# A decoder layer with a mixture of experts: an added weight area, a transposed key/value store, and moved and unread products in the front and the router

### What does this kernel compute?

```python
h = rmsnorm(x, g_mix);  z = h @ w_in            # 68 tiles of 128 columns: q, k, x, v, gates
b_lru = (rglru(causal_conv(xr)) * gelu(gr)) @ w_br_lru
q, k = partial_rope(rmsnorm(q), pos), partial_rope(rmsnorm(k), pos)
att, kv_new = attend(q, k, v)                   # prompt: banded and dilated; samples: over a cache
b_att = att @ w_br_att
x = x + (sigmoid(g_lru) * b_lru + sigmoid(g_att) * b_att) @ w_out
hf = rmsnorm(x, g_ffn)
x = x + moe(hf)                                 # softmax router, top 4 of 32 experts, clamped SwiGLU
x = x + sigmoid(rmsnorm(x, g_ple) @ w_ple_gate) * (ple @ w_ple)
return x, kv_new, conv_new, h_new
```

### Which lines change?

- A further SBUF area, `extra`, of 2 MB takes part 5 of expert 0. It is loaded before the wait on the last output projection; the rotation of the other areas moves by one place. Several small tiles are joined to make room, and the scratch for GpSimd's DMA descriptors is set to 1024.
- Keys and values of all tokens are stored as they lie, features on partitions, with one transfer each (`kvT`), and are put in order on the host. Only the 8 samples' new rows (96 by 128 for all heads) are still transposed, and are stored by 12 small transfers each for keys and values. The values of the prompt are still transposed for the attention. Semaphores are merged.
- At the start, TensorE runs five products of a constant, and the sum of squares uses a constant written by GpSimd, so that it needs no loaded constant. `cst` is waited for after the first four product tiles.
- The softmax of the sample scores and the load of the sigmoid's table come earlier on ScalarE, and on VectorE two multiplications of the recurrence come later.
- In the router the transposes of the last 8 rows of x move behind the rank products, and five products that nobody reads are run: two while the sum of squares is awaited, one after the transposes, and two around the gather of expert 0. The stores of the small outputs are split in two.
- At the end, the second half of w_ple_gate doesn't wait for the gate product of the last expert.

```diff
--- before.py
+++ after.py
...
@@ -255,18 +254,20 @@
...
         Z = Zb[:, :].rearrange("p (n t) -> p n t", t=T)
-        cst = sb("cst", [P, NCST])
+        misc = sb("misc", [P, NCST + 772 + T + 46 + 2])
+        cst = misc[:, 0:NCST]
+        small = misc[:, NCST:NCST + 772 + T]
+        sm = misc[:, NCST + 772 + T:NCST + 772 + T + 46]
         feat = sb("feat", [P, KT, NFEAT])
-        gqk = sb("gqk", [P, 2])
+        gqk = misc[:, NCST + 772 + T + 46:NCST + 772 + T + 48]
         HL = sb("HL", [P, 2 * KT * T])
...
         attT = sb("attT", [P, HPG, T])
-        sm = sb("sm", [P, 64])
-        nsp = sb("nsp", [P, 6, KT])
-        small = sb("small", [P, 772 + T])
+        extra = sb("extra", [P, 4096])
         pvrows = small[:, 0:128]
+        nsp = small[:, 0:6 * KT].rearrange("p (a k) -> p a k", a=6)
         prod = small[:, 128:224]
...
@@ -353,7 +354,7 @@
...
-            return slots[(6 * r + s - 1) % DEPTH]
+            return slots[(6 * r + s - 2) % DEPTH]
@@ -365,9 +366,9 @@
...
-            return full[(6 * r + s - 1) % DEPTH]
-        wpg = [slots[s].rearrange("p (k n) -> p k n", k=4) for s in (0, 1)]
+            return full[(6 * r + s - 2) % DEPTH]
+        wpg = [w.rearrange("p (k n) -> p k n", k=4) for w in (extra[:, :], slots[6])]
@@ -395,6 +396,10 @@
...
+        ones0 = attT[:, 0, 0:P]
+        warm = attT[:, 0, 0:2 * P]
+        eps0 = attT[:, 1, 0:1]
...
@@ -495,8 +500,7 @@
...
             sp.wait_ge(S.at_pv, 8)
-            sp.wait_ge(S.tk_out, 16 * KV_STORES)
-            sp.wait_ge(S.vt_out, 16 * KV_STORES)
+            sp.wait_ge(S.row_out, 16 * 2 * NHEAD)
             half(a["w_out"], 4, wout[1], S.wout_in)
@@ -515,7 +519,8 @@
...
             sp.wait_ge(S.lru_y, 1)
-            general(1, 1)
+            sp.wait_ge(S.kv_out, 32)
+            general(1, 2)
             sp.wait_ge(S.bl_mm, KT)
@@ -528,9 +533,10 @@
...
             sp.dma_start(pT, a["pT"]).then_inc(S.wpl_in, 16)
+            sp.dma_start(extra[:, :], weights(0, 5)).then_inc(S.extra_in, 16)
             sp.wait_ge(S.wo_mm, KT)
-            general(0, 5)
             general(1, 0)
+            general(1, 1)
@@ -538,11 +544,11 @@
...
             sp.wait_ge(S.lg_mm, 2)
-            general(1, 2)
-            for i in range(9, 13):
-                sp.wait_ge(used[i - 9], 1)
+            general(1, 3)
+            for i in range(10, 14):
+                sp.wait_ge(used[i - 10], 1)
                 general(i // 6, i % 6)
-            load(2, 2, 2, first=1)
+            load(2, 2, 2, first=2)
             load(3, 3, 3)
@@ -562,15 +568,14 @@
...
                 half(a["w_ple_gate"], 0, wpg[0], S.wpg_in)
-                sp.wait_ge(S.g0_mm, E)
                 half(a["w_ple_gate"], 4, wpg[1], S.wpg_in)
...
                 sp.wait_ge(S.kv_copy, 16 * (NS + 1) * NG)
-                sp.wait_ge(S.conv_out, 48)
-                sp.wait_ge(S.h_out, 32)
+                sp.wait_ge(S.conv_out, 96)
+                sp.wait_ge(S.h_out, 64)
...
@@ -601,6 +606,9 @@
...
+            pe.wait_ge(S.ones_ok, 2)
+            for _ in range(5):
+                mm(PS[:, 5, 0:2 * P], ones0, warm, start=True, stop=True)
             w = ring[:, 0, :].rearrange("p (t k n) -> p t k n", t=4, k=KT)
@@ -610,8 +618,8 @@
...
                 if t == 0:
-                    pe.wait_ge(S.cst_in, 16)
                     sum_sq(4, hT, 1)
+            pe.wait_ge(S.cst_in, 16)
             pe.wait_ge(S.h_ok, 1)
...
@@ -648,24 +656,30 @@
...
-            def token_rows(kv):
-                z0 = (ZK, ZV)[kv]
-                n = 9 * kv
-                for b, (t0, nt) in enumerate(BLK):
+            def sample_rows(kv, bank, at):
+                pe.wait_ge(S.new_ok, 2 * kv + 1)
+                nc.tensor.transpose(PS[0:96, bank, at:at + P], newcols[kv], ident).then_inc(S.row_mm, 1)
+            def value_rows():
+                n = 0
+                for b, (t0, nt) in enumerate(BLK[0:2]):
                     for g in range(NG):
-                        if n % 9 >= 3:
+                        if n >= 3:
                             pe.wait_ge(S.tk_ev, n - 2)
+                        else:
+                            pe.wait_ge(S.gate_ev, 14 + n)
                         for h in range(HPG):
-                            last = nc.tensor.transpose(PS[0:nt, 4 + n % 3, h * P:(h + 1) * P],
-                                                       Z[:, z0 + g * HPG + h, t0:t0 + nt], ident)
+                            last = nc.tensor.transpose(PS[:, 4 + (n + 1) % 3, h * P:(h + 1) * P],
+                                                       Z[:, ZV + g * HPG + h, t0:t0 + nt], ident)
                         last.then_inc(S.tk_mm, 1)
...
                 pe.wait_ge(S.conv_done, 1)
-                pe.wait_ge(S.tk_ev, 9)
+                pe.wait_ge(S.new_ok, 2)
                 for j in range(KT):
...
@@ -732,12 +746,12 @@
...
             pe.wait_ge(S.roped, 2)
-            token_rows(0)
+            pe.wait_ge(S.qkn_ev, 14)
+            sample_rows(0, 4, 0)
             z_tiles(40, 44)
...
             pe.wait_ge(S.z_evac, ZV + NHEAD)
-            pe.wait_ge(S.gate_ev, 16)
-            token_rows(1)
+            value_rows()
...
@@ -763,8 +777,11 @@
...
                 weigh(it)
+                if it == 0:
+                    pe.wait_ge(S.sb_ev, 1)
+                    sample_rows(1, 7, P)
                 if it == 1:
-                    pe.wait_ge(S.sb_ev, 1)
+                    pe.wait_ge(S.new_ok, 4)
                 if it in (1, 3, 5):
@@ -803,6 +820,9 @@
...
                     last.then_inc(S.wo_mm, 1)
+                if m == KT + 1:
+                    for _ in range(2):
+                        mm(PS[:, 2, 0:T], ones, hT[:, 0, :], start=True, stop=True)
                 if m in (5, KT + 1):
@@ -819,6 +839,11 @@
...
+            def idle_product(n):
+                for _ in range(n):
+                    mm(PS[:, 2, 0:T], ones, xc[:, 0, :], start=True, stop=True)
@@ -831,7 +856,7 @@
...
             pe.wait_ge(S.rms_ok, 2)
-            for b in range(3):
+            for b in range(2):
                 rows_of_x(b)
@@ -854,6 +879,9 @@
...
             mm(PS[:, 0, 3 * E:4 * E], ones, sums[:, 2 * E:3 * E], start=True, stop=True).then_inc(S.rk_mm, 1)
+            rows_of_x(2)
+            pe.wait_ge(S.ht_ev, 1)
+            idle_product(1)
@@ -862,7 +890,8 @@
...
                 early = isinstance(n, int) and n == 0 and slot < 4
-                w = (slots[slot] if early else place(r, slot)).rearrange("p (k n) -> p k n", k=4)
+                whole = isinstance(n, int) and n == 0 and slot == 5
+                w = (slots[slot] if early else extra[:, :] if whole else place(r, slot)).rearrange("p (k n) -> p k n", k=4)
                 f = slot % 2 * CAP
@@ -930,8 +959,10 @@
...
                     pe.wait_ge(S.w_part, 48)
+                elif isinstance(n, int) and n == 0:
+                    pe.wait_ge(S.extra_in, 16)
                 else:
-                    pe.wait_ge(arrival(r, s), 16 * (3 * q + (6 * r + s - 1) // DEPTH + 1))
+                    pe.wait_ge(arrival(r, s), 16 * (3 * q + (6 * r + s - 2) // DEPTH + 1))
@@ -1071,7 +1104,7 @@
...
-            act.wait_ge(S.cst_in, 16)
+            act.wait_ge(S.ones_ok, 2)
             root(1, rstd[:, :], PS[:, 4, 0:T], 1.0 / D).then_inc(S.rms_ok, 1)
...
@@ -1107,16 +1141,20 @@
...
-            def rows_out(kv):
-                for b, (t0, nt) in enumerate(BLK):
-                    direct = kv == 1 and b < 2
-                    if kv == 1 and b == 2:
-                        act.wait_ge(S.tk_out, 16 * KV_STORES)
+            def new_cols(kv):
+                z0 = (ZK, ZV)[kv]
+                A(newcols[kv].rearrange("p (n b) -> p n b", n=NHEAD), Z[:, z0:z0 + NHEAD, NP:T], ACT.Copy).then_inc(S.new_ok, 1)
+            def new_rows(kv, bank, at):
+                act.wait_ge(S.row_mm, kv + 1)
+                A(newrows[kv], PS[0:96, bank, at:at + P], ACT.Copy).then_inc(S.new_ok, 1)
+            def value_rows():
+                for b in range(2):
                     for g in range(NG):
-                        n = 9 * kv + 3 * b + g
+                        n = 3 * b + g
                         act.wait_ge(S.tk_mm, n + 1)
-                        dst = vtok[:, b, g * CH:(g + 1) * CH] if direct else stages[kv][b][g][0:nt]
-                        A(dst, PS[0:nt, 4 + n % 3, :], ACT.Copy).then_inc(S.tk_ev, 1)
+                        A(vtok[:, b, g * CH:(g + 1) * CH], PS[:, 4 + (n + 1) % 3, :], ACT.Copy).then_inc(S.tk_ev, 1)
@@ -1160,17 +1198,24 @@
...
             both(5)
-            evacs(36, 40)
-            rows_out(0)
+            evacs(36, 38)
+            act.wait_ge(S.roped, 2)
+            new_cols(0)
+            evacs(38, 40)
+            new_rows(0, 4, 0)
             shift(act, 2, 3)
-            evacs(40, 44)
-            shift(act, 2, 4)
+            evacs(40, 42)
             act.wait_ge(S.sp_exp, 1)
...
-            act.wait_ge(S.conv_out, 48)
+            evacs(42, 43)
```

(117 more changed lines are left out.)

### What does the profiler show before the change?

The page is one execution under the profiler, slowest core; times in us unless marked ns, Lnnn a source line. Parts: engine busy times, 40 slices in busy tenths (PEclk is TensorE's granted clock), DMA queues, the critical chain, the costliest instruction groups (busy, mean ns, idle before and its releaser), DMA issues.

```text
span 1371.9 us, 15640 instructions
## 1 busy us (share of the span) xinstructions
PE 1321.7 (96%) x6629; PEld 675.7 (49%) x6629; DVE 371.4 (27%) x524; ACT 219.1 (16%) x401; POOL 17.2 (1%) x33
## 2 busy tenths in 40 slices
PE   7999999999989999999999999999999999999987
PEld 6787878888863333333333343333333333333336
DVE  3078714321241212222121112212212121121224
ACT  3312146323021110101101011100010000001011
POOL 0000111000000000000000000000000000000000
PEclk9999999999999999999999999999999999999999
DMA  9889999979968999999999999999999999999970
GB/s 389 333 307 382 309 389 373 296 274 386 402 245 357 430 427 427 428 427 428 428 429 428 427 427 426 428 428 427 428 428 428 429 429 429 428 428 427 427 302 34
DMA packets 49817, 530.65 MB, mean 387 GB/s; under 512 B 4941, under 2 KB 5213, under 8 KB 21029
## 3 DMA queue, kind: packets, MB, share of 16 engines
q1 hardware_dynamic: 34500, 470.43, 82.1%
q10 hardware_dynamic: 13841, 54.68, 11.0%
q0 software_dynamic: 1424, 4.76, 1.7%
HBM read 525.10 MB, written 58.38 MB: 425 GB/s over the span
## 4 chain that ended last, share of the span: by engine, by line
PE 74%; DMA 19%; DVE 3%; ACT 2%; issue 0%; SPq 0%; POOL 0%; ACTq 0%; DVEq 0%
PE PS L869 37%; DMA ring<-in_wexp 15%; PE PS L596 14%; PE PS L924 3%; PE PS L885 3%; PE PS L780 3%; DMA Zb<-in_wexp 3%; PE PS L1053 2%; PE PS L803 2%; PE PS L906 2%; DVE ring L1387 1%; PE PS L876 1%; ACT Zb L1264 1%; PE PS L675 1%; PE PS L610 1%; DMA cst<-in_cst 1%
## 5 line engine op out<-in xcount | busy, mean ns | idle before, releaser
L869 PE MATMUL PS<-ring,Zb 128*64 128x512 f32 x2304 | 515.8, 598 | 14.7 <-DMA ring<-in_wexp 12.7
L869 PEld LDWEIGHTS PS<-ring,Zb 128*64 128x64 f32 x2304 | 161.0, 137 | 328.8 <-issue 297.5
L596 PE MATMUL PS<-HL,ring 128*128 128x264 f32 x1024 | 232.2, 386 | 0.0
L596 PEld LDWEIGHTS PS<-HL,ring 128*128 128x128 f32 x1024 | 193.1, 190 | 32.6 <-issue 0.4
L1632 DVE COPY attT<-PS 64x512 f32<-64x512 f32 x32 | 21.9, 683 | 326.9 <-PE PS L869 326.9
L1272 ACT ACTIVATE Zb<-Zb 128x512 f32<-128x512 f32 x32 | 20.2, 630 | 448.0 <-DVE Zb L1612 448.0
L869 PE MATMUL PS<-Zb 128*64 128x512 f32 x392 | 88.9, 595 | 1.3 <-DMA Zb<-in_wexp 1.1
L869 PE MATMUL PS<-HL,Zb 128*64 128x512 f32 x368 | 83.5, 596 | 2.5 <-DMA HL<-in_wexp 2.5
L1602 DVE TENSOR_TENSOR xc<-xc,PS 128x528 f32<-128x528 f32 x64 | 44.9, 701 | 108.8 <-PE PS L924 106.8
L924 PE MATMUL PS<-Zb,attT 128*128 128x264 f32 x240 | 71.6, 419 | 0.0
L1264 ACT ACTIVATE Zb<-PS 128x512 f32<-128x512 f32 x32 | 19.1, 597 | 327.9 <-PE PS L891 327.9
(11 more groups left out here) (244 smaller groups left out, 881.6 us busy)
## 6 DMA issues: line engine op xcount, KB each, us to landing
ring<-in_wexp SPq DMA_DIRECT2D x144, 2048.0 KB, 27.3
Zb<-in_wexp SPq DMA_DIRECT2D x24, 2048.0 KB, 28.4
HL<-in_wexp SPq DMA_DIRECT2D x23, 2048.0 KB, 27.2
ring<-in_win SPq DMA_DIRECT2D x16, 2048.0 KB, 13.0
out_kvs<-in_cache ACTq DMA_DIRECT2D x8, 4032.0 KB, 32.9
out_kvs<-in_cache ACTq DMA_DIRECT2D x8, 1984.0 KB, 16.8
ring<-in_kt SPq DMA_DIRECT2D x2, 2048.0 KB, 16.0
ring<-in_vt SPq DMA_DIRECT2D x2, 2048.0 KB, 15.6
```

The costliest lines, as they stand in the source:

```text
L596: last = mm(PS[:, z_bank(n), 0:T], w[:, k, t * P:(t + 1) * P], hT[:, k, :], start=(k == 0), stop=(k == KT - 1))
L869: last = mm(PS[CAP * h:CAP * (h + 1), bank, :], src[:, k, f:f + CAP], part(k, h) if alone else w[:, k, h * CH:(h + 1) * CH], start=(not se ...
```

### How long did it take before?

| | |
|---|---|
| time, median of 3 runs | 1373.55 us (1373.32 to 1376.43) |
| profiled execution, its own time | 1373.72 us |
| its span | 1371.9 us |
| TensorE busy | 1321.7 us (96%) |
| TensorE weight load busy | 675.7 us (49%) |
| VectorE busy | 371.4 us (27%) |
| ScalarE busy | 219.1 us (16%) |
| moved by DMA | 530.65 MB, mean 387 GB/s |
| software queue's packets | 1424 packets, 4.76 MB, 1.7% of 16 engines' span |
| chain that ended last | PE 74%, DMA 19%, DVE 3%, ACT 2% |

### What happened to the run time?

Faster: a run takes 0.67% less time than it did.

| | before | after |
|---|---|---|
| time, median | 1373.43 us (1372.76 to 1376.43, 6 runs) | 1364.93 us (1363.77 to 1368.95, 6 runs) |
| ratio | | 0.9933, 95% interval 0.9919 to 0.9946 |
| profiled execution, its own time | 1373.72 us | 1363.77 us |
| its span | 1371.9 us | 1361.9 us |
| TensorE busy | 1321.7 us | 1319.8 us |

The kernel is faster by 0.67%, 8.5 us by the medians. The profiled execution after is the fastest of its six, so that its difference, 10 us, is a little larger.

What follows compares the result with a forecast made beforehand. The prediction took TensorE's order to bound the kernel up to about 415 us, then the unbroken weight stream. Its terms, 4.9 + 2.3 + 5.5 + 1.8 + 0.7 = 15.2 us, gave 1358.4 us, range 1352 to 1366.

Steps and rivals of the forecast that it cites:

- the forecast of faster: Whole kernel: expected 1358.4 us, with chances 0.93 faster, 0.04 same, 0.03 slower.
- The bound: From about 415 us the weight stream runs without pause at 428 GB/s; its start and parts already loaded set the end.
- The added area: Near 385 us, idle DMA engines load one more 2 MB part, so the later stream has one less: 4.9 us.
- its strongest way to slower: Front: row stores, split stores and small scratch delay GpSimd's queue, holding gates and w_out: 20 us more, ending at 1378.
- The start: First product tiles: a warm first tile and no 1.18 us wait for constants, limited by the sum of squares: 2.3 us.
- The transposes and the gates: Front: two rounds of 36 transposes become 24 and 2 small ones, 5.5 us; the wait on ScalarE's gates goes, 1.8 us.
- The router: Eight of 24 transposes beside VectorE's top-k leave the path, but VectorE holds the next step: 0.7 us gained.
- the clock stays up: Router: TensorE's clock stays up after eight transposes leave the path, part of the 0.7 us gain.
- no loss: End of the kernel: the forecast saw no time lost there.

Runs made afterwards that it cites:

- A seventh kernel with the products: The kernel after with the six convolution stores issued by SyncE and 46 unread transposes put back on TensorE: 1381.38 us, ratio 0.9999 to the kernel before.

### Why the forecast of faster held, and why the gain was smaller than its sum

The main cause of the gain is shown. It is the front, up to the router, and not the added area. Without the area, and with GpSimd's descriptor scratch at its former size, the kernel took 1364.92 us, 0.9926 of the kernel before beside it (0.9913 to 0.9939); the kernel after took 0.9933 (0.9919 to 0.9946). All of the gain is there without the area. In the profiled executions the router's last tile starts at 398.05 us before, at 388.43 after and at 389.00 without the area. Within the front only a part of the transposes was tested by a run; the rest of its division is read from the two profiles.

**The bound.** The forecast said that once expert 0's first part is read, the DMA stream of weights runs without a pause, so that the end moves with its start. The second half held: from expert 0's first product to the first product with the last part it took 903.3 us before and 901.8 after, and the 8.25 us that the first product came earlier all arrived at the end. The first half was wrong: it was read from the stretch from 600 to 1300 us. The stream paused for 1.9 us near 436 us before, and for 5.4 us near 430 us after.

**The added area, forecast 4.9 us: 1.5 us.** This step failed. The forecast took one part fewer to load as time saved. But the area takes part 5 of expert 0 and is then outside the rotation, as is the place of part 4. While TensorE multiplies by those two parts (3.4 us each) it frees nothing that the stream may use, and the stream stands still until the next expert's first part is read. The hole grew by 3.5 us, and 4.9 less 3.5 is 1.4. With the area out of the stream the hole was 2.1 us, and the stretch from the first product to the last part was 903.3 us, as before. With the area filled a second time the hole at 430 us was 2.0 us, and one of 3.3 us came at 480: in this phase all areas are full and TensorE sets when they come free, so that a lead beyond the rotating areas is not kept. Only what lies over until the DMA engines are the limit counts.

**What the area cost, not forecast.** It was paid for with the scratch, of which the forecast said only, as its strongest way to slower, that the stores could hold ScalarE's gates, at 20 us. That happened, on a smaller scale. With the scratch of 1024 the six stores of the convolution's inputs start 7 to 10 us apart, the last lands at 186.96 us, and ScalarE's first gate starts at 186.99. TensorE waited 1.16 us there in the fastest execution, 1.42, 2.40 and 2.77 us in the profiles of three kernels with the same front up to there. With the former scratch they start 0.75 us apart and the wait is 0. Not all of it was won: TensorE then waited 2.01 us for VectorE at the sample scores, and the router's last tile started at 389.00 us, against 388.43, 389.01 and 391.12 us in three kernels with the small scratch. The Trainium skill, "DMA: Bandwidth & Descriptors", section "Terms", says that GpSimd's software path writes its descriptors to rings in SBUF, while the hardware path feeds them to the engines directly; the trace agrees as far as the spacing of these stores followed the size of that scratch, with nothing else changed in the front. The same page's section "Issuing engine by pattern" says that the path of SyncE and ScalarE is generally faster. The measurement differs for these stores: issued by SyncE they took 30 to 43 us to land instead of 6 to 10, and the kernel took 1390.45 us. In a kernel that had the stores on SyncE and 46 more transposes, though, executions ran from 1365.47 to 1393.52 us, so that this price is not a fixed one.

**The start, forecast 2.3 us: 2.4 us.** The first tile took 2.50 and 2.05 us for its halves, instead of 6.30 together, and the sum of squares waits for VectorE and no longer for the constants. No run took the unread products at the start alone away, so that their share is not shown.

**The transposes and the gates, forecast 5.5 and 1.8 us.** The transposes' own time fell by 5.0 us, near the forecast: 0.27 and 3.12 us, with 0.27 more for the samples' values, instead of 4.34 and 4.36. The wait at the gates, forecast to go, is a step that failed: it fell only from 1.80 to 1.16 us, with another cause: before, ScalarE was busy with the softmax of the sample scores, now it waits for a store. A wait of 1.23 us for VectorE at the sample scores, which the forecast didn't name, went as well, and so did one of 0.66 us for a gate ahead of the values' transposes, while that for the sample keys grew by 0.6 us. The front gained 9.6 us in sum. That this is also the forecast's 2.3 + 5.5 + 1.8 is luck: its own terms gave 2.4 + 5.0 + 0.6, and waits that it didn't name gave most of the rest. With 46 transposes put back the kernel took 1366.75 us (0.9941, 0.9919 to 0.9963), not to be told from the kernel after, while 5.4 us more were expected. In the profile they took 4.7 us and cost the front 3.1: they took away a wait for the store before they took time.

**The router, forecast a gain of 0.7 us: a loss of 1.37.** The step that failed is "the clock stays up". With fewer transposes ahead of the ranks TensorE waits 1.91 us for VectorE, which sets this step. Five kernels with the five unread products, in which the clock stayed at full speed, took 13.46 or 13.47 us from the router's last tile to expert 0's first product, a gain of 0.3 us on the 13.74 of the kernel before. In the kernel after, the granted clock was 0.66 from 395 to 400 us, just in the gather (2.93 us instead of 1.94) and in an unread product ahead of it (1.09 us for two matmuls that take 0.61 warm), and the way took 15.11 us. A seventh kernel with the products took 16.76 us at the low clock. Without the five products it took 14.86 us, 1.5 of them lost to the low clock and 1.6 more in expert 0's first products, and the kernel took 1365.82 us, within the noise of the kernel after. Where the low clock falls thus costs 0 to 3.3 us. The Trainium skill, "TensorE: Matmul & The Clock Gate", section "What's actually happening", says that the throttled state is the default and activity releases it; in the kernel after, the dip does come behind a wait of 1.91 us, but the five kernels without a dip there have the same wait, so that the trace doesn't tell what let the clock fall. Whether the five products help stays open.

**The sum.** 9.62 (front) less 1.37 (router) plus 1.55 (area) plus 0.20 (the end) is 10.0 us, the difference of the two profiled spans. The forecast's 15.2 had 3.4 us too much for the area and 2.1 for the router. The 0.2 at the end, where the forecast saw no loss, is the clock's: in the kernel before the low clock fell in the last expert's down products (8.8 us), in the profile after it did not (7.1 us), and TensorE waited 0.71 us for w_ple_gate instead. In three kernels with the area in which it did fall there, the way from the last part to the end was 57.1 to 57.3 us, against 56.8 before: a loss of 0.3 to 0.5 us. The medians differ by 8.5 us, 1.5 less than the profiles. The slower executions were not profiled; the waits of 2.4 and 2.8 us at the gates and the moving low clock, seen in the profiles of the other kernels, are of that size, but how much each took there is not shown.

### What carries over to other kernels?

Memory for one more load ahead is worth its transfer time only while the loads, and not the readers, set the pace: look for the stretch in which all areas are full, and check which releases are missing there. When that memory comes out of a queue's scratch, put the price of the queue beside it: here the kernel without both was not to be told from the kernel with both (0.9926 and 0.9933 of the time before). A store whose landing releases a buffer is part of the chain, however small it is; work taken off an engine ahead of such a wait first lengthens the wait.

### What did the runs show of the hardware?

- Six small stores issued by GpSimd start 0.75 us apart with the former descriptor scratch and 7 to 10 us apart with one of 1024.
- The same six stores issued by SyncE held up its instruction stream for up to 11.46 us each, and landed 29.6 to 43.1 us after their issue. GpSimd's landed after 5.6 to 9.8 us spaced out, and after 10.2 to 15.8 us when issued back to back.
- The low clock moved between executions and kernels with nearly the same code: at 190 us with the area filled twice (the gates' 52 matmuls took 13.52 instead of 11.84 us), at 395 us in the kernel after, at 400 us before, and in neither place in three others. In the last expert's down products it fell in six profiles of nine (8.4 to 8.8 us instead of 7.1), the kernel before among them, but not in the kernel after.
